# The second layer's split input weights are made during the first layer and loaded ready

### What does this kernel compute?

```python
def mixer_layer(x, ...):
    h = rms_norm(x, norm_g)
    proj = jnp.einsum('btd,dn->btn', h, w_in)      # w_in: 1024 x 3912, float32
    (aq, ak, av, ag, iq, ik, iw, bq, bf, bi, bg, cq, ck, cv, cg) = jnp.split(proj, SPLIT_IDX, axis=-1)
    ...   # sparse attention with top-k keys (a), HGRN2 recurrence (b), retention (c), each gated
    y = jnp.concatenate([ya, yb, yc], axis=-1)
    return x + jnp.einsum('btm,md->btd', y, w_out), ...
```

### What does the change do?

In the first layer, ScalarE and VectorE also split the second layer's 64 chunks, four in each of the blocks 1 to 16, in two pairs (`next_high`, `next_low`). A pair is loaded as float32 into the first half of the 8 KB staging buffer, its float16 halves are written into the second half of it, and both halves are stored to a scratch array `w16_d` in memory (`load_next`, `store_next` on SP). The second layer loads each group of both halves from there straight into `w_in_hi` and `w_in_lo`, by two DMAs a group; it splits nothing, and TensorE's first use of a group waits for those two DMAs. The second layer's 16 loads are issued ahead of its first block's other DMAs. Some unused code for GpSimd is dropped.

```diff
+    w16_d = scratch("w16_d", [2, P, DC * N_IN], F16)
...
+        splits = l == 0
+        prepares = l + 1 < DEPTH
...
+                def load_next(k):
+                    n0, wd = next_columns(k)
+                    sp.dma_start(wst[:].rearrange("p u n -> p (u n)")[:, 0:wd], w_in[l + 1, :, n0:n0 + wd]).then_inc(next_in, 16)
+                def store_next(k):
+                    n0, wd = next_columns(k)
+                    flat = wst[:].rearrange("p u n -> p (u n)")
+                    sp.wait_ge(next_lo, 2 * k + 2)
+                    for half in range(2):
+                        src = flat[:, 512 * (2 + half):512 * (3 + half)].bitcast(F16)[:, 0:wd]
+                        sp.dma_start(w16_d[half, :, n0:n0 + wd], src).then_inc(next_st, 16)
+                    if k + 1 < PAIRS:
+                        load_next(k + 1)
...
                 load_x(0)
                 sp.dma_start(ng[:], norm_g[l, :, :]).then_inc(gains, 16)
-                for i, (g, c) in enumerate(chunks):
+                for g in range(0 if splits else NG):
+                    n0, wd = DC * GOFF[GROUPS[g][0]], DC * GROUPS[g][1]
+                    for half, dst in enumerate((wh, wl)):
+                        sp.dma_start(dst[:, n0:n0 + wd], w16_d[half, :, n0:n0 + wd]).then_inc(w_stage_in[g], 16)
+                    if g == 0:
+                        load_constants()
+                for i, (g, c) in enumerate(chunks if splits else ()):
...
                 for b in range(NBLK):
+                    if b >= 1 and prepares:
+                        store_next(2 * b - 2)
                     if b >= 1:
                         sp.wait_ge(ql_ok, b)
                         store_pairs(q16_d, b - 1, P, qh, ql, st_q)
...
                     if b < NB:
                         sp.wait_ge(xl_ok, b + 1)
                         load_x(b + 1)
+                    if b >= 1 and prepares:
+                        store_next(2 * b - 1)
...
                     if isinstance(t, int) and t == 0:
-                        pe.wait_ge(w_lo_ok[g], DC)
+                        if splits:
+                            pe.wait_ge(w_lo_ok[g], DC)
+                        else:
+                            pe.wait_ge(w_stage_in[g], 32)
...
+                def next_high(t, par, u):
+                    act.wait_ge(next_in, 32 * t - 16 + 16 * u)
+                    if u or not isinstance(t, int) or t > 1:
+                        act.wait_ge(next_st, 64 * t - 64 + 32 * u)
+                    for i in range(2):
+                        c, src, hi, _ = next_chunk(t, par, u, i)
+                        A(hi, src, ACT.Copy, scale=ng_next[:, c:c + 1]).then_inc(next_hi, 1)
...
                 def block_of(t, T, par):          # ScalarE
+                    ahead = prepares and (not isinstance(t, int) or t > 0)
+                    if ahead:
+                        next_high(t, par, 0)
                     read_proj(t, "bqf")
...
                         split_weights(3, 4)
+                    if ahead:
+                        next_high(t, par, 1)
                     act.wait_ge(f_ok, t + 1)
...
+                    if ahead:                      # VectorE
+                        next_low(t, par, 0)
                     if not isinstance(t, int) or t > 0:
                         query_low(t - 1, P)
...
+                    if ahead:
+                        next_low(t, par, 1)
                     dve.wait_ge(kt_ok, t + 1)
...
+                def next_low(t, par, u):
+                    dve.wait_ge(next_hi, 4 * t - 2 + 2 * u)
+                    for i in range(2):
+                        c, src, hi, lo = next_chunk(t, par, u, i)
+                        V.scalar_tensor_tensor(out=lo, in0=src, scalar=ng_next[:, c:c + 1], in1=hi, op0=ALU.mult,
+                                               op1=ALU.subtract).then_inc(next_lo, 1)
```

More of the change, by code:

```diff
@@ L42 @@
 SPARE = (6, 7)
-POOL_GROUPS, POOL_LOW = range(0), ()
 MASKED = 30000.0
@@ L120, in recurrent_half @@
             bmask = sb("bmask", [P, P])
-            ng = sb("ng", [P, DC])
+            ng, ng_next = sb("ng", [P, DC]), sb("ng_next", [P, DC])
             qg, kg = sb("qg", [P, HD]), sb("kg", [P, HD])
@@ L173, in recurrent_half @@
             chunks = [(g, c) for g in range(NG) for c in range(DC)]
-            prep, gains, w_scaled = sem("prep"), sem("gains"), sem("w_scaled")
+            prep, gains = sem("prep"), sem("gains")
+            next_in, next_hi, next_lo, next_st = (sem(n) for n in ("next_in", "next_hi", "next_lo", "next_st"))
             x_sq, x_ms, x_rs, xh_ok, xl_ok, xT_ok, hTh_ok, hTl_ok = (sem(n) for n in (
@@ L228, in low_done, with next_width, next_chunk, next_columns @@
                 g, c = chunks[i]
-                return w_lo_ok[g], DC if g in POOL_GROUPS else c + 1
-            def on_pool(i):
-                return chunks[i][0] in POOL_GROUPS and chunks[i][1] in POOL_LOW
+                return w_lo_ok[g], c + 1
+            WIDE = [g for g in range(NG) if GROUPS[g][1] == 512]
+            PAIRS = 2 * NB
+            def next_width(t):
+                return 512 if not isinstance(t, int) or t < NB - 1 else GROUPS[GI["kvi"]][1]
+            def next_chunk(t, par, u, i):
+                wd = next_width(t)
+                c = 4 * (1 - par) + 2 * u + i
+                cols = slice(i * wd, (i + 1) * wd)
+                flat = wst[:].rearrange("p u n -> p (u n)")
+                hi, lo = (flat[:, 512 * k:512 * (k + 1)].bitcast(F16) for k in (2, 3))
+                return c, flat[:, cols], hi[:, cols], lo[:, cols]
+            def next_columns(k):
+                t, u = k // 2 + 1, k % 2
+                wd = next_width(t)
+                g = WIDE[(t - 1) // 2] if wd == 512 else GI["kvi"]
+                n0 = DC * GOFF[GROUPS[g][0]] + (4 * (1 - t % 2) + 2 * u) * wd
+                return n0, 2 * wd
             def head_square(state, j):
@@ L259, in store_pairs, with load_constants @@
                                          src[kv * HD:(kv + 1) * HD, :, 0:T]).then_inc(done, 16)
+                def load_constants():
+                    for d, s in ((rope[:], c_rope[:, :, :]), (causal[:], c_causal[:, :]), (dmat[:], c_dmat[:, :, :]),
+                                 (lrow[:], c_lrow[:, :, :]), (ksc[:], c_ksc[:, :, :]), (gt[:], c_gt[:, :, :]),
+                                 (bmask[:], c_bmask[:, :]), (qg[:], q_g[l, :, :]), (kg[:], k_g[l, :, :]),
+                                 (hg[:], h_g[l, :, :]), (rg[:], r_g[l, :, :]),
+                                 (ng_next[:], norm_g[min(l + 1, DEPTH - 1), :, :])):
+                        sp.dma_start(d, s).then_inc(consts, 16)
@@ L261, in _ @@
                 load_x(0)
                 sp.dma_start(ng[:], norm_g[l, :, :]).then_inc(gains, 16)
-                for i, (g, c) in enumerate(chunks):
-                    if i == DC:
[L265 to L269, removed]
+                for g in range(0 if splits else NG):
[4 more added lines that the diff above has]
+                        load_constants()
@@ L270, in _ @@
+                for i, (g, c) in enumerate(chunks if splits else ()):
+                    if i == DC:
+                        load_constants()
                     before = last_in(stage_of[i], i)
@@ L311, in _ @@
                     sp.dma_start(y_d[b, 0:T, 0:512], ga[0:T, :]).then_inc(st_y, 16)
+                    if b == 0 and prepares:
+                        if splits:
+                            sp.wait_ge(*low_done(len(chunks) - 1))
+                        load_next(0)
                 sp.wait_ge(ql_ok, NBLK)
@@ L324, in _ @@
                 sp.wait_ge(st_y, 48 * NBLK)
+                if prepares:
+                    sp.wait_ge(next_st, 32 * PAIRS)
             @block.tensor
@@ L467, in split_weights @@
                 def split_weights(g0, g1):
-                    for i in range(DC * g0, DC * g1):
+                    for i in range(DC * g0, DC * g1 if splits else DC * g0):
                         g, c = chunks[i]
@@ L608, in block_of @@
                     rsqrt(msoh, rsoh, rso[0:T, 1, :], sso[0:T, 1, :], 2 * t + 2)
[L610 to L616, removed]
                 pool.wait_ge(prep, 1)
                 rsqrt(x_ms, x_rs, rsx[:], ssx[:], 1)
-                for n, i in enumerate(i for i in range(len(chunks)) if on_pool(i)):
-                    split_low(i, n + 1)
                 block_of(0, P)
@@ L698, in block_of @@
                     first = isinstance(t, int) and t == 0
+                    ahead = prepares and not first
+                    if ahead:
+                        next_low(t, par, 0)
                     if not isinstance(t, int) or t > 0:
@@ L851, in split_weights @@
                 def split_weights(g0, g1):
-                    for i in range(DC * g0, DC * g1):
+                    for i in range(DC * g0, DC * g1 if splits else DC * g0):
                         g, c = chunks[i]
-                        if on_pool(i):
-                            continue
```

(3 more changed lines are left out.)

### What does the profiler show before the change?

How to read it: one execution, slowest core, us unless ns; L and a number is a source line. 1 busy time by engine, 2 the same in 40 slices (tenths; PEclk the granted TensorE clock), 3 DMA queues, 4 the chain that set the end, 5 groups by cost and what they waited for, 6 DMA issues and landing times. The chain is left out here.

```text
span 4010.7 us, 57011 instructions
## 1 busy us (share of the span) xinstructions
PE 3583.2 (89%) x17620; PEld 1679.4 (42%) x17620; DVE 2646.0 (66%) x6168; ACT 2326.2 (58%) x4386; POOL 1007.2 (25%) x1712
## 2 busy tenths in 40 slices
PE   5999999985889889999769999999768898899997
PEld 3555555541333333343335555555413333333433
DVE  7666666657676677666276666676576767675652
ACT  5333333327788888877253333333277888888762
POOL 0100100013543333334100100000145433333341
PEclk8999999997899899999979999999978999999998
DMA  5111111115201000011151111111152010000111
GB/s 186 39 40 39 38 39 40 40 23 142 75 23 38 24 23 21 23 36 41 38 190 39 38 41 39 38 40 39 28 138 78 18 40 21 23 21 23 37 41 39
DMA packets 168514, 194.54 MB, mean 49 GB/s; under 512 B 76576, under 2 KB 114464, under 8 KB 168288
## 3 DMA queue, kind: packets, MB, share of 16 engines
q1 hardware_dynamic: 168288, 192.01, 15.8%
HBM read 130.57 MB, written 61.36 MB: 48 GB/s over the span
## 5 line engine op out<-in xcount | busy, mean ns | idle before, releaser
L1444 ACT ACTIVATE signs<-sc,mid 128x1152 bf16<-128x1152 f32 (+14 forms) x720 | 974.7, 1354 | 276.3 <-POOL mid L1500 265.8
L362 PE MATMUL PJ<-w_in_hi,hTh 128*128 128x512 f16 (+2 forms) x2176 | 813.6, 374 | 33.1 <-DVE w_in_lo L858 33.1
L363 PE MATMUL PJ<-w_in_lo,hTh 128*128 128x512 f16 (+2 forms) x2176 | 812.2, 373 | 0.0
L365 PE MATMUL PJ<-w_in_hi,hTl 128*128 128x512 f16 (+3 forms) x1904 | 705.8, 371 | 0.0
L1349 PE MATMUL PV<-pt,va_p 128*65 128x512 f32 x1088 | 583.9, 624 | 67.4 <-ACT pt L1424 59.7
L1497 POOL TENSOR_SCALAR dlt<-cnta,stp 128x1 f32<-128x1 f32 (+1 forms) x720 | 291.4, 405 | 1073.0 <-ACT signs L1444 1069.6
L1592 DVE SCALAR_TENSOR_TENSOR sc<-rl,iwb,sc 128x512 f32<-128x512 f32 (+4 forms) x602 | 422.1, 717 | 209.7 <-ACT rl L1415 202.7
L1529 DVE CUSTOM_DVE_ANT_0 junkb<-AX,mneg 128x512 bf16<-128x512 f32 (+4 forms) x720 | 412.2, 601 | 72.4 <-PE AX L1294 52.5
L1500 POOL TENSOR_SCALAR mid<-mid,dlt,stp 128x1 f32<-128x1 f32 (+1 forms) x720 | 436.3, 606 | 75.6
L1415 ACT ACTIVATE rl<-AX 128x512 f32<-128x512 f32 (+5 forms) x688 | 347.1, 531 | 79.2 <-PE AX L1307 73.7
L1424 ACT ACTIVATE pt<-LG 128x512 f32<-128x512 f32 (+2 forms) x612 | 329.6, 553 | 95.6 <-PE LG L1334 93.0
(11 more groups left out here) (264 smaller groups left out, 5850.5 us busy)
## 6 DMA issues: line engine op xcount, KB each, us to landing
yt<-y_d SPq DMA_DIRECT2D x32, 512.0 KB, 3.5
out<-xr SPq DMA_DIRECT2D x32, 512.0 KB, 2.6
w_in_hi<-in SPq DMA_DIRECT2D x40, 256.0 KB, 5.1
w_stage<-in SPq DMA_DIRECT2D x40, 256.0 KB, 4.3
x<-in SPq DMA_DIRECT2D x16, 512.0 KB, 3.8
w_in_lo<-in SPq DMA_DIRECT2D x32, 256.0 KB, 5.9
y_d<-ga SPq DMA_DIRECT2D x32, 256.0 KB, 2.0
q<-q_d SPq DMA_DIRECT2D x32, 256.0 KB, 2.8
```

The costliest lines, as they stand in the source:

```text
L362: mm(out, hTh[:, par, c, 0:T], weights(g, c, wh), start=(c == 0), stop=False)
L363: mm(out, hTh[:, par, c, 0:T], weights(g, c, wl), start=False, stop=False)
L365: last = mm(out, hTl[:, par, c, 0:T], weights(g, c, wh), start=False, stop=(c == DC - 1))
L1444: A(signs[p][0:T, 0:W], sc[u % 3][0:T, 0:W], ACT.Sign, scale=-1.0, bias=small[u % 3]["mid"][0:T, :], accum_out=small[u % 3]["cnta"][0:T, : ...
```

### What were the times without the change?

| | |
|---|---|
| median of 3 runs | 4007.61 us (4006.83 to 4009.12) |
| profiled execution: its time, its span | 4012.47 us, 4010.7 us |
| PE busy | 3583.2 us, 89% of the span |
| DVE busy | 2646.0 us, 66% |
| ACT busy | 2326.2 us, 58% |
| POOL busy | 1007.2 us, 25% |
| mean granted TensorE clock | 0.945 of full speed |
| HBM read, written | 130.57 MB, 61.36 MB |

### What did the forecast say?

TensorE was taken to bound the steady blocks. 30.6 us (second layer's block 0) + 4 (its start) - 6 (new wait for x) - 1 (first layer) = 27.6 us saved, so 3980 us, range 3970 to 3991.

### Faster or slower?

About level: a run takes 0.34% less time than it did.

The changed kernel takes 3991.28 us (median of 8 runs, 3985.90 to 3998.49), against 4005.52 us of the kernel before (median of 8). The ratio is 0.9966, with a 95% interval from 0.9957 to 0.9975. That is faster by 14.2 us, about half of the forecast 27.6 us, and above the upper end of the range by 0.3 us. Every trace is of one execution: 4012.47 us of the kernel before and 3998.49 us of the changed one, each longer than its median.

A forecast was written before the change was run, and what follows sets the result against it.

The forecast's parts named there:

- What bounds the steady blocks: Steady blocks: TensorE bounds the kernel, with bqf copies 49.1 us apart and ScalarE waiting 4.5 us for TensorE before each.
- TensorE never waits there: First layer, where the added pairs fall in the 4.5 us wait and the 1.7 us wait for kkT: TensorE has no waits.
- a few us of slack: Second layer, VectorE's chain behind ScalarE's late square: a few us of slack, so TensorE loses 6 us.
- The first layer, 1 us: First layer's 16 blocks: 2.6 us more each on ScalarE, 2.8 on VectorE, falling in existing waits; 1 us lost on all.
- The second layer's block 0, 30.6 us won less 6 us: Second layer's block 0: 79.65 us is 30.6 over a steady block and goes; a new wait for x costs 6.
- The new wait: Second layer: block 1's x queues behind the weights, lands at about 2058, wanted at 2048.3; TensorE loses 6 us.
- The start of the second layer, 4 us: Before the second layer's first bqf copy: without splits it comes at about 2025.5, not 2029.57, saving 4 us.
- The strongest way to be slower: First layer: extra 2 MB and late pairs hold TensorE's chain 3 us in 16 blocks, 48 us, about 4028 us; slower 0.03.

### Why was the prediction wrong: the second layer as forecast, the first layer mis-sized?

**The main cause.** The second layer gains about what was forecast, and the first layer pays 11.6 us for it by its last block, where 1 us was forecast: the float32 pairs it splits for the second layer are loaded too late, and ScalarE stands at them in front of the block's own work. That it is the first layer that pays was shown by letting it prepare the halves while the second layer still split its own: 4021.7 us, 14.8 us slower than the kernel before. That it pays for late loads, and not for work or traffic, was shown by moving things only: with the first load issued earlier and the second pair of each block taken later on both engines, all the work and every byte kept, the kernel took 3978.5 us, and the first layer's last bqf copy stood at 844.5 us (before: 845.2 us; changed kernel: 856.8 us). That kernel's gain, a ratio of 0.9929 or about 28 us, is what the forecast had for the change. VectorE's chain hands on ScalarE's wait and not its own added work: VectorE's next step behind the second pair waited 1.7 us for ScalarE before, and in every full-width block of the changed kernel it still waits some 0.2 us.

**What bounds the steady blocks.** TensorE, at 49.07 us a block: right. But the prediction read "TensorE never waits there" as room, and gave VectorE's chain a few us of slack; that TensorE shows no wait doesn't say so. VectorE reaches cks, the last step whose result TensorE's transposes need behind the fifth group, only some 0.4 us before TensorE wants it: with cks starting 0.4 us later within the block than before (20.89 against 20.49 us after the block's first copy, that of group bqf) the block lasts 49.10 us, with 1.0 us later 49.67 us, with 1.95 us later 50.66 us. Past about 0.4 us nearly every delay of that chain is paid.

**The first layer, 1 us: this step failed.** The prediction laid the splits' durations, 2.6 us a block on ScalarE and 2.8 on VectorE in two pairs, beside ScalarE's idle times (4.5 us ahead of the bqf copy, 1.7 us ahead of the logarithm). The first slot does hold its pair: the idle time falls from 4.5 to 3.3 us and the copy isn't late. The second was never seen with a full-width pair on time; with the narrower pair of 328 columns, a wait of 0.3 us and 1.0 us of work, the logarithm starts as before, 9.80 us after the bqf copy, and the block lasts 49.07 us. What the prediction left out of this term is when the data land.
- First pair: its load is issued at the end of block 0, at 108.14 us, behind block 0's last store. ScalarE, in fixed order, stands 8.89 us at it, with the bqf copy behind it. Issued at 85.91 us, it costs nothing and the distance to the second bqf copy falls from 84.99 to 79.97 us, 5.0 us. The distance behind it falls from 51.07 to 49.22 us, as the second pair of that block comes earlier with it.
- Second pair: both pairs of a block share one source buffer, so the second load can only be issued when VectorE has read the first pair, and it is issued behind that pair's two stores. In the fifth split block SP issues it at 317.20 us, ScalarE is ready at 319.5 us, and starts at 322.31 us. In the 14 full-width blocks the wait is 1.2 to 1.9 us (in two of them 4.6 and 2.8 us), the slot 1.7 us, the work 1.3 us: from the third distance on the logarithm and all that hangs on it come 0.9 to 2.5 us late. That is the 5.1 us of the third and later distances. Taken behind a later copy of ScalarE (gc), where the data had landed, the second pair costs nothing.

The Trainium skill, page Trainium Kernel Development and Optimization, section Best Practices, says to double-buffer so that transfers overlap computing. The trace agrees: here a single source buffer put a wait of 1.2 to 4.6 us in front of ScalarE in each full-width block. A second buffer was not tried; the later place gave the overlap with one.

**The second layer's block 0, 30.6 us won less 6 us: right in sum.** The distance from the first to the second bqf copy fell from 79.65 to 54.49 us, 25.2 us, where 24.6 was forecast. The prediction put the 30.6 us down to waits and held-up steps. Only 20.3 us of them were idle time of TensorE; the rest was the block's work at a granted clock of 0.83, and it came back with the waits (clock 1.00 after). As the prediction took the whole distance, the sum didn't suffer. The new wait was forecast too: the next block's rows, 0.5 MB, are issued behind all weights at 2046.18 us and ScalarE can square them only at 2071.17 us, after 8.17 us of idleness. The Trainium skill, page DMA: Bandwidth & Descriptors, section Queues, rings and completion order, says that each DMA engine takes descriptors in the order of its ring; by that rule the trace agrees, 25 us after the issue against a median of 3.8 us for the first layer's loads of this size and kind in the kernel before. Of the 5.4 us that this block still has over a steady one, where 6 were forecast, TensorE's waits behind those rows are 4.2 us and a wait for weights 0.9 us. This split is not the same in every build: in the kernel with both pairs' loads in time the rows cost 1.2 us and the second group's weights 2.24 us, followed by some 3.4 us at half the clock. With the rows' load then moved ahead of the last three groups their wait vanished, but the distance only fell from 54.31 to 52.44 us, because the wait for the second group (1.95 us) and the slow stretch behind it stayed.

**The start of the second layer, 4 us: nearly right.** From its first DMA to the first bqf copy it took 19.16 instead of 22.20 us, 3.0 us less. With the first layer's loads mended it took 16.52 us, 5.7 us less, though nothing of the second layer was changed: there some 4 matmuls of the first group started 0.43 us apart before TensorE came to its full clock, in the changed kernel some 11. So this term depends on the clock that TensorE happens to have, and what set it was not followed up.

**Not in the forecast.** The second layer's later blocks lost 2.4 us in sum, 0.2 to 0.6 us in every second one, though nothing in the source of those blocks changed (below). The traces also differ by +1.3 and -1.1 us in the attention parts, which vary by 4.1 and 7.5 us over six traces.

**The other side.** The strongest way to be slower had late pairs holding TensorE by 3 us in each of 16 blocks. The mechanism was right, and it is what happened; the size was 0.4 us on average from the third copy on, with 3.5 and 1.8 us in the first two distances. The prediction named this danger and left it out of the sum.

### What carries over to other kernels?

- Work moved into an engine's idle gap is free only if its data have landed when the gap opens. In an engine that takes its work in fixed order, a late load holds all that stands behind it; price the landing (issue time, what stands ahead in the queue, when the buffer comes free) beside the duration.
- That the bounding engine shows no waits doesn't mean that the chains feeding it have slack. Compare when the last of them ends with when it is wanted: here it was 0.4 us in 49 us.
- Bulk loads issued ahead of everything also go ahead of the next small load that is needed. Put that one among them, but price it by what TensorE loses to it in that very build: here it brought 1.9 us of 5.2, since a wait for weights and a slow stretch stayed.
- A block full of waits can cost more than its waits: of 30.6 us over a steady block 20.3 were idle time, and the rest was the slower clock, which went with them.

### What did the runs show of the hardware that was not expected?

- VectorE stands still at the turn of its loop in the second layer for 3.5 to 3.75 us with no releaser in the profile, in the kernel before too, where that gap lies in its idle time. In the changed kernel a second stop follows, ahead of the RECIPROCAL. VectorE's timeline there:

```profile
2197.43 0.69 DVE L916 TENSOR_TENSOR ql<-ATT,qh 128x512 f16<-128x512 f32 x1 [3.72 <-issue]
2198.77 0.29 DVE L774 TENSOR_SCALAR ef<-ef 128x256 f32<-128x256 f32 x1 [0.66 <-ACT ef L583]
2199.97 1.75 DVE L775 RECIPROCAL ef<-ef 128x256 f32<-128x256 f32 x1 [0.91 <-DVE ef L774]
```

  The second stop is 0.5 to 0.9 us in six blocks; it makes cks 0.5 to 0.9 us late and the block 0.2 to 0.6 us longer, in every second block, each a turn of the loop of two. The kernel in which the first layer prepares the halves and the second layer still splits its own weights has the first stop and not the second, in the same source lines, and blocks of 49.07 us:

```profile
2225.51 0.69 DVE L916 TENSOR_TENSOR ql<-ATT,qh 128x512 f16<-128x512 f32 x1 [3.72 <-issue]
2226.86 0.29 DVE L774 TENSOR_SCALAR ef<-ef 128x256 f32<-128x256 f32 x1 [0.66 <-ACT ef L583]
2227.18 1.75 DVE L775 RECIPROCAL ef<-ef 128x256 f32<-128x256 f32 x1
```

  The two programs differ ahead of that loop, in how much VectorE's program holds there. Where the loop's instructions lie in memory may be the cause; this was not tried and stays open.
- The second layer's 16 MB of weights, as 16 loads, most of 1 MB and 8 KB a partition, came at 401 to 433 GB/s in a stretch of 31.5 us. As 64 loads of 256 KB and 2 KB a partition, some of which had to wait for their buffers, the best stretch, 15.75 us long, had 382 to 399 GB/s.
- A pause of 1.95 us of TensorE early in the second layer was followed by some 3.4 us at 1.2 GHz (granted clock 0.83 over that stretch of 10 us), in the kernel with both pairs and the rows' load moved. Without the rows' move, 2.24 us of waiting were followed by 3.4 us at the slow clock. In the changed kernel's own trace, with a wait of 0.9 us at the same place, matmuls stayed 0.215 us apart.
